# Four norm sums multiplied with ones as a high and a low part, in place of one 32-bit product

## The edit

The matrix of ones gets a copy in float32r, `ones_r`, which POOL writes among the constants. In each of the four stages ACT copies the finished sum to float32r (`sum_high`, 128x1024), DVE subtracts that copy from the sum (`sum_low`, 128x1024), and `run_stat` waits for the low part in place of the sum and takes two products per half, low and high, that accumulate in PSUM. The two parts lie where the stage's buffers of squares lie, the low part over the sum itself. The semaphores `const_ready`, `total_ready` and `token_root` are merged into others that count the same events.

```diff
+        ones_r = sb("ones_r", [P, P], F32R)
...
+            with ExitStack() as parts:
+                parts_start = [sb(f"sum_start{b}", [P, S], F32R, parts) for b in range(2)]
             tmp = [sb(f"tmp{b}", [P, S], F32, rec) for b in range(4)]
...
+            pool.tensor_copy(ones_r[:, :], ones[:, :])
...
             def run_stat(seg):
                 claim(tiles.use(seg, 8))
-                pe.wait_ge(sq_summed, SUMMED[seg] + RUN_SUMS)
-                for h in halves:
-                    last = pe.matmul(ps[tiles.use(seg, 8)[0]][:, h], ones[:, :], sq(seg, 0)[:, h],
-                                     start=True, stop=True)
+                pe.wait_ge(sum_lo, STAT[seg] + 1)
+                for n in (1, 0):
+                    for h in halves:
+                        last = pe.matmul(ps[tiles.use(seg, 8)[0]][:, h], ones_r[:, :],
+                                         sum_parts(seg)[n][:, h], start=(n == 1), stop=(n == 0))
                 last.then_inc(stat_filled, 1)
...
+            def sum_high(seg):
+                act.wait_ge(sq_summed, SUMMED[seg] + RUN_SUMS)
+                act.activation(sum_parts(seg)[1][:, :], sq(seg, 0), ACT.Copy).then_inc(sum_hi, 1)
...
             split_hi(pieces.use("recA", 3), (in_filled, 1))
+            sum_high("start")
             root("start")
...
                 for k in range(4, KT):
                     square(seg, k)
+                sum_high(seg)
                 ahead_of_root()
                 root(seg)
...
                 first_high(F, 7)
+                sum_high("recE")
                 part_high(F, "T1", 2)
...
                 part_high(F, "T2", 2)
+                sum_high("attE")
                 first_high(F, 4)
...
+            def sum_low(seg):
+                dve.wait_ge(sum_hi, STAT[seg] + 1)
+                dve.tensor_tensor(sum_parts(seg)[0][:, :], sq(seg, 0), sum_parts(seg)[1][:, :].bitcast(F32),
+                                  ALU.subtract).then_inc(sum_lo, 1)
...
             split_lo(pieces.use("recA", 3))
+            sum_low("start")
             norm_ready("start")
...
                 for k in range(1, KT):
                     sum_square(seg, k)
+                sum_low(seg)
                 ahead_of_root()
                 norm_ready(seg)
...
                 part_sum(F, "T2", 1)
+                sum_low("recE")
                 part_low(F, "T1", 1)
...
                 part_low(F, "T2", 2)
+                sum_low("attE")
                 first_low(F, 4)
```

More of the change, by code:

```diff
@@ L267, in hawk_fox_yoco @@
             t_sum = [sb(f"t_sum{b}", [P, BANK], F32, ffn0) for b in range(2)]
+            with ExitStack() as parts:
+                parts_ffn0 = [sb(f"sum_ffn0{b}", [P, S], F32R, parts) for b in range(2)]
             with ExitStack() as sq_end:
@@ L275, in hawk_fox_yoco @@
             gate_up = [[gate0, up_both[0]], [gate1, up_both[1]]]
+            with ExitStack() as parts:
+                parts_rec = [sb(f"sum_rec{b}", [P, S], F32R, parts) for b in range(2)]
             with ExitStack() as sq_start:
@@ L310, in hawk_fox_yoco @@
         with ExitStack() as ffn1:
+            with ExitStack() as parts:
+                parts_att = [sb(f"sum_att{b}", [P, S], F32R, parts) for b in range(2)]
             with ExitStack() as att_end:
@@ L367, in hawk_fox_yoco @@
         drained = [sem(f"drained{s}") for s in range(4)]
-        const_ready = sem("const_ready")
         const_written = sem("const_written")
@@ L382, in hawk_fox_yoco @@
         sq_summed = sem("sq_summed")
+        sum_hi = sem("sum_hi")
+        sum_lo = sem("sum_lo")
         xl_ready = sem("xl_ready")
@@ L437, in hawk_fox_yoco @@
         token_rows_ready = sem("token_rows_ready")
-        total_ready = sem("total_ready")
-        token_root = sem("token_root")
+        token_step = sem("token_step")
         inv_ready = sem("inv_ready")
@@ L522, in sq, with sum_parts @@
             return {"start": tmp, "recE": sq_rec, "ffn0E": sq_ffn0, "attE": sq_att}[seg][n][:, :]
+        def sum_parts(seg):
+            return {"start": parts_start, "recE": parts_rec, "ffn0E": parts_ffn0, "attE": parts_att}[seg]
         def x_halves(seg):
@@ L913, in _ @@
                                           base=base, pattern=[[-1, HEADS]], channel_multiplier=1)
-                last.then_inc(const_ready if n == 2 else const_written, 1)
-                pool.wait_ge(const_ready if n == 2 else const_written, 1 if n == 2 else 3 + n)
+                last.then_inc(const_written, 1)
+                pool.wait_ge(const_written, 3 + n)
             def gain_piece(use, gain):
@@ L1006, in _ @@
             pool.memset(ones_row, 1.0).then_inc(const_written, 1)
-            pool.wait_ge(const_written, 5)
+            pool.wait_ge(const_written, 6)
             pool.memset(causal[:, :], 0.0).then_inc(const_written, 1)
-            pool.wait_ge(const_written, 6)
+            pool.wait_ge(const_written, 7)
             pool.affine_select(out=causal[:, S - P:], in_=causal[:, S - P:], compare_op=ALU.is_ge, fill=NEG, base=0,
                                pattern=[[-1, P]], channel_multiplier=1).then_inc(const_written, 1)
-            pool.wait_ge(const_written, 7)
+            pool.wait_ge(const_written, 8)
             select(0)
@@ L1120, in out_and_stat @@
                         run_stat(seg)
-            pe.wait_ge(const_ready, 1)
+            pe.wait_ge(const_written, 5)
             def x_tile(m):
@@ L2254, in _ @@
                 act.activation(by_block(row_sq[b % 2][:, :]), token_rows(b), ACT.Square,
-                               accum_out=total[:, b:b + 1]).then_inc(total_ready, 1)
-                act.wait_ge(total_ready, b + 1)
+                               accum_out=total[:, b:b + 1]).then_inc(token_step, 1)
+                act.wait_ge(token_step, 2 * b + 1)
                 act.activation(inv[:, b:b + 1], total[:, b:b + 1], ACT.Sqrt, scale=1.0 / D,
-                               bias=EPS).then_inc(token_root, 1)
+                               bias=EPS).then_inc(token_step, 1)
         @block.vector
@@ L3071, in _ @@
             chain(dve.tensor_tensor(z, z, over, ALU.add))
-            dve.wait_ge(const_written, 5)
+            dve.wait_ge(const_written, 6)
             chain(dve.tensor_tensor_scan(e, ones_row, z, 0.0, ALU.mult, ALU.add))
@@ L3112, in pair @@
                         if is_first(i) and n == 0:
-                            dve.wait_ge(const_written, 7)
+                            dve.wait_ge(const_written, 8)
                         dve.tensor_tensor_reduce(out=ps[slot][:, 0:wide], in0=ps[slot][:, 0:wide],
@@ L3210, in norm_rows @@
             def norm_rows(b):
-                dve.wait_ge(token_root, b + 1)
+                dve.wait_ge(token_step, 2 * b + 2)
                 dve.reciprocal(inv[:, b:b + 1], inv[:, b:b + 1]).then_inc(inv_ready, 1)
```

## The computation

```python
def rmsnorm(x, g):
    xf = x.astype(jnp.float32)
    y = xf * lax.rsqrt(jnp.mean(xf * xf, axis=-1, keepdims=True) + EPS)
    return (y * g.astype(jnp.float32)).astype(x.dtype)
...
    for layer in range(DEPTH):
        xn = rmsnorm(h, norm_mix[layer])
        if layer < N_A:
            ...
            mix = recurrent_mixer(...)
        else:
            if layer == N_A:
                k, v, c = shared_kv_forget(h, norm_kv, w_kvf, b_forget)
            mix = forgetting_attention(xn, w_q[j], w_o[j], k, v, c)
        h = h + mix
        h = h + swiglu(rmsnorm(h, norm_ffn[layer]), w_ffn_in[layer], w_ffn_out[layer])
    return rmsnorm(h, norm_final)
```

## Where the time went without the edit

| | |
|---|---|
| device time, median of 3 runs | 2226.4 us (2226.28 to 2227.3) |
| span of the profiled execution | 2225.0 us (its own device time is not listed apart) |
| PE busy | 2200.1 us, 99% |
| DVE busy | 1674.3 us, 75% |
| ACT busy | 1181.8 us, 53% |
| POOL busy | 360.3 us, 16% |

### One profiled run, no edit

One profiled execution on the slowest core, in us unless ns is written; L12 is line 12 of the kernel. 1 busy time (PEld: TensorE's weight loads), 2 busy tenths in 40 slices (PEclk: granted clock), 3 DMA queues, 4 the chain that ended last, 5 costly groups with the idle time before them and its releaser, 6 DMA issues.

```text
span 2225.0 us, 28679 instructions
## 1 busy us (share of the span) xinstructions
PE 2200.1 (99%) x10393; PEld 1832.6 (82%) x10393; DVE 1674.3 (75%) x2353; ACT 1181.8 (53%) x1873; POOL 360.3 (16%) x352
## 2 busy tenths in 40 slices
PE   8999999999999999999999999999999999999998
PEld 7888887888888888887888888888888888888886
DVE  7677788787778777688666766775777778888866
ACT  5543576355555555356666666754535555555525
POOL 4000000022222222021111111102002222222200
PEclk9999999999999999999999999999999999999999
DMA  5120300367676676431111111132136666666652
GB/s 152 48 59 26 95 15 24 133 133 133 132 133 133 127 131 124 129 115 29 39 30 39 39 39 39 30 105 76 39 133 117 126 124 128 127 129 128 129 168 86
DMA packets 208983, 208.03 MB, mean 93 GB/s; under 512 B 9704, under 2 KB 153296, under 8 KB 208848
## 3 DMA queue, kind: packets, MB, share of 16 engines
q0 software_dynamic: 39168, 75.51, 20.7%
q1 hardware_dynamic: 167952, 126.43, 19.1%
q10 hardware_dynamic: 1728, 4.31, 0.7%
HBM read 122.28 MB, written 83.95 MB: 93 GB/s over the span
## 4 chain that ended last, share of the span: by engine, by line
PE 93%; DVE 4%; ACT 1%; issue 1%; DMA 0%; ACTq 0%; POOL 0%; DVEq 0%; POOLq 0%
PE ps L1239 37%; PE ps L1044 18%; PE ps L1327 14%; PE ps L1440 10%; PE ps L1485 3%; PE ps L1472 3%; PE ps L1576 3%; PE ps L1453 1%; PE ps L1452 1%; PE ps L1555 1%; PE ps L1129 0%; PE ps L1518 0%; PE ps L1093 0%; PE ps L1412 0%; PE ps L1395 0%
## 5 line engine op out<-in xcount | busy, mean ns | idle before, releaser
L972 POOL DMA_DIRECT2D spill<-c x256 | 223.6, 926 | 727.1 <-DVE c L2698 498.4
L2567 DVE TENSOR_TENSOR ring_l<-raw_ffn,ring_h 128x512 fp32r<-128x512 f32 x320 | 222.4, 697 | 154.6 <-ACT ring_h L1804 153.2
L1804 ACT ACTIVATE ring_h<-raw_ffn 128x512 fp32r<-128x512 f32 x320 | 198.8, 625 | 196.5 <-PE ps L1239 103.7
L1897 ACT ACTIVATE c<-ps 128x512 f32<-128x512 f32 x256 | 150.2, 597 | 13.2
L1440 PE MATMUL ps<-xh,wh_att 128*128 128x512 f32 x368 | 148.6, 404 | 1.6 <-DVE wl_att L2269 1.6
L2162 ACT ACTIVATE probs<-ps,nmax 128x896 f32<-128x896 f32 (+7 forms) x128 | 95.1, 743 | 99.0 <-DVE nmax L3114 97.2
L1804 ACT ACTIVATE ring_h<-w_sum 128x512 fp32r<-128x512 f32 x112 | 69.5, 624 | 147.2 <-PE ps L1044 38.9
L1440 PE MATMUL ps<-xh,wl_att 128*128 128x512 f32 x368 | 143.9, 391 | 0.0
L1440 PE MATMUL ps<-xl,wh_att 128*128 128x512 f32 x368 | 143.9, 391 | 0.0
L3121 DVE TENSOR_TENSOR ptl<-ps,pth 128x512 fp32r<-128x512 f32 (+1 forms) x160 | 96.8, 634 | 51.8 <-ACT pth L2197 50.5
L2698 DVE TENSOR_TENSOR c<-ps,c 128x512 f32<-128x512 f32 x192 | 123.4, 683 | 4.8 <-PE ps L1327 4.5
(11 more groups left out here) (411 smaller groups left out, 6305.5 us busy)
## 6 DMA issues: line engine op xcount, KB each, us to landing
spill<-c POOLq DMA_DIRECT2D x256, 256.0 KB, 5.9
raw_ffn<-in_w_ffn_in SPq DMA_DIRECT2D x88, 512.0 KB, 5.3
raw_ffn<-in_w_ffn_out SPq DMA_DIRECT2D x44, 512.0 KB, 7.3
resid<-spill SPq DMA_DIRECT2D x24, 512.0 KB, 7.2
raw<-in_w_rec_in SPq DMA_DIRECT2D x16, 512.0 KB, 5.6
spill<-resid POOLq DMA_DIRECT2D x16, 512.0 KB, 3.0
raw_att<-in_w_kvf SPq DMA_DIRECT2D x16, 512.0 KB, 4.0
xin<-in_x SPq DMA_DIRECT2D x4, 1024.0 KB, 9.8
```

What stands on the lines that cost most here:

```text
L972: pool.dma_start(spill[m, :, half * BANK:(half + 1) * BANK], block[:, :], accum_op=ALU.add).then_inc(sem, 16)
L1804: act.activation(F.ring_h[slot][:, :], src, ACT.Copy).then_inc(F.unit_hi, 1)
L1897: act.activation(dst[:, :], y if what == "s5" else w, ACT.Copy).then_inc(out_tapped, 1)
L2567: dve.tensor_tensor(F.ring_l[slot][:, :], src, F.ring_h[slot][:, :].bitcast(F32), ALU.subtract).then_inc(F.unit_lo, 1)
```

## Measured

The kernel now needs 0.86% more time.

| | before | after |
|---|---|---|
| median | 2226.59 us (2226.28 to 2227.3, 4 runs) | 2246.09 us (2245.09 to 2246.26, 4 runs) |
| profiled execution | 2225.0 us span | 2244.4 us span, 2246.26 us |
| mean granted clock of TensorE | 0.999 | 0.996 |

The ratio is 1.0086, with a 95% interval from 1.0074 to 1.0098: slower by 19.5 us, where 2245.8 us were predicted. In the kernel after, the lines are: the product L1095, the copy L1668, the subtraction L2318, the root L1675 and L1677.

A forecast was written before the change was run, and what follows sets the result against it. PE, busy 99% of the span, was taken as the bound. Start 8.7, recE 1.5, ffn0E 2.0 and attE 7.2 sum to 19.4 us on 2225.0, thus 2244.4; with 1.4 from span to median 2245.8 us, range 2240 to 2249.

The forecast's parts named there:

- the two large gaps: In stages start and attE, PE stands waiting for the subtraction: 7.1 us in start, 5.6 us in attE.
- The clock: Behind the gaps in start and attE, PE's granted clock falls and its rise costs 2.4 us each.
- the clock doesn't fall in attE: Rival: attE's shorter gap brings no slow clock, or it is back at once; 17.0 us slower, 2243.4 us; chance 0.25.
- costs nothing: Rival: the clock costs nothing in either gap, start or attE; 14.6 us slower, 2241.0 us; chance 0.07.
- The saving of the new type: In every stage, the sum's four matmuls take 0.91 us in place of 1.72: 0.81 us less, 3.2 for four.
- recE: Stage recE: copy and subtraction delay DVE's further blocks by 1.7 us, and PE at its wait for DVE: +1.5 us.
- ffn0E: Stage ffn0E: sum's product 0.5 us late, and a DVE step waiting some 1.5 us for POOL: +2.0 us.
- One of the signs that I named: In the four stages, the sum's four L1080 matmuls stand 0.23 us apart, not 0.43.
- the join: In recE, where PE waits for DVE at 388.92, 1.02 us before; a delay of DVE comes through in full there.
- The product's lateness: In ffn0E, the sum's product ends at 992.3 in place of 991.8, so rstd and DVE's forget chain are 0.5 us late.
- the meeting with POOL: In ffn0E, a late weight split moves POOL's gain multiply onto DVE's L3055, which waits some 1.5 us.
- faster: Rival: the parts are ready before PE asks in every stage, only the 3.2 us saving remains, 2223.2 us; chance 0.03.

The follow-up runs named there:

- the last kernel: Kernel before with split product in start and attE alone, copy and subtraction where the sum is ready, lru step ahead, PE's product later: 2225.85 us, ratio 0.9996.
- The last kernels: Kernel before with high part alone: 2224.33 us; with first lru step ahead: 2226.65; with both: 2223.48; with split in start and attE, ready in time: 2225.85.

## Review

### Why the prediction held, and where it missed

**The mechanism and the two large gaps** are shown. PE stood 6.7 us longer in "start" (7.1 predicted; PE came to its wait 0.46 later in this execution, and the subtraction ended at 47.88 where 47.95 was predicted) and 5.7 in "attE" (5.6), behind queues and not behind the new work itself: placing the same instructions earlier removes 16.5 us.

**The clock** was put at 2.4 us for each gap; work in both gaps brings back 5.0. The price of one gap is not a constant, though: 2.6 us in "start" and 2.1 in "attE", half of the work done at the slow clock or a little less. That the mean of the two falls near 2.4 is partly luck. The second fall, for which the earlier trace rows gave less ground, came with a gap of 5.6 us. The rivals "the clock doesn't fall in attE" and "costs nothing" are out.

**The saving of the new type**, 0.81 us as predicted, shows where the clock is up: 0.7 us in "recE" and "ffn0E", where PE starts the product after a wait, and 0.8 in "attE" of the last kernel. One of the signs that I named was wrong: the four matmuls were to stand 0.23 us apart in every stage. In "start" and "attE" they stand 0.43 us apart or more, since the clock falls ahead of them. The total isn't touched, as saving and clock add up the same way: 1.9 us behind the gap of "start", with 2.4 - 0.8 = 1.6 predicted, and 1.4 in "attE", with 1.6.

**"recE"** was right in its sum, 1.5, and wrong in a step of it. DVE's delay reaches PE in full, as computed, but I let it do so at the join alone, with PE's waits for DVE up to there grown from 1.0 to 3.3 us in sum. The wait at the join did not grow: it is 1.02 as before. What is new stands ahead of it: 0.2 for the subtraction, 1.06 for the PSUM tile of the sum (a wait for ACT, and not for DVE), 0.2 for DVE's split at 395.46; with the join 2.5. The claim of that tile by the "up" product, 8 us behind the sum, showed no wait in the rows before because PE came 0.9 us late for it. `root` was later by 1.7 us, as computed, and PE earlier by 0.4.

**"ffn0E"**: 1.9 us against 2.0, with both terms off; that the sum is right is luck, as the errors cancel. The product's lateness is worth 0.8, not 0.5; the meeting with POOL 1.1, not 1.5. The move of a DMA through a late split into another engine's way is shown by undoing it.

**The rival "faster"** was priced at 3.2 us. The last kernels show that this was too much even if all parts were ready: DVE's conv result limits "start" to 0.5 us, and the product also covered the wait for `recA` 2. The 3.2 also count 0.8 each for "recE" and "ffn0E", where by the prediction's own rows DVE sets the time behind the product.

### What to carry to other kernels

A cheaper instruction on the engine that bounds is paid for by what prepares its operands, and the price is set by the queue ahead of the preparation, not by its duration: 2.3 us of work cost 8.6 here, and 1.3 at another place in the lists. Ask first how much earlier than the bound engine the operand is ready; where it is just in time, place the preparation at the point where its input is ready, or let the instruction that writes the input write the new type (here at the price of the low part). And where several us of TensorE's idle time are unavoidable, count the slow clock behind them, 2.1 to 2.6 us each here, or give the engine something to do.

### What the runs showed of the hardware

In gaps of 6.6 and 5.6 us in TensorE's work the granted clock fell to 0.50 before the work resumed, and it stayed there for the first 5.6 and 4.6 us of the work. In a gap of 1.7 us (the earlier placement, "start") it stayed at 1.00. 28 matmuls whose results are overwritten kept it at 1.00 in "start", and the sum's product still began at 48.04.

A DVE operation on 16 partitions and 1024 elements that reads both operands from SBUF, 1.21 us alone, took 2.18 to 2.28 when it began within a POOL multiply of 128x1024, and ended 1.1 us after POOL did. The one before it, which reads PSUM, took 1.21 beside the same multiply. The order of the two engines mattered: the small step L3092 took 1.31 in place of 0.67 when it began within POOL's cast, and when it began first (1012.87, in the changed kernel) it took 0.67 and the cast 1.49 in place of 1.04. POOL's multiply took 1.90 each time.
